# The first pair of experts loaded straight into the staging area: a two-layer decoder step with a mixture of experts on one core

## The chip, the core and the metric

The kernel runs on one core of one Trainium2 chip. The metric is the device time of one execution in microseconds. One execution of each kernel is taken by the hardware profiler; its own time is given beside its span.

## What is computed

One inference step of a decoder with two layers, over 592 rows (16 learned rows, 512 prompt rows, 8 x 8 new rows) of 1024 values in fp32. Each layer is a token mixer (a short gated convolution in layer 0, a Conformer convolution in layer 1), a normalisation, a mixture of experts, and a normalisation:

```
g    = argmax(softmax(x @ rg_w + rg_b))                  # one of 4 groups
w, e = top_2(softmax((x @ re_w + re_b)[group g]))        # two of its 8 experts
hid  = silu(x @ w_gate[e]) * (x @ w_up[e])               # 1024 -> 256, 32 experts
out  = sum over the two experts of  gate * (hid @ w_down[e])      # 256 -> 1024
x    = layer_norm(ALPHA * x + out)
```

Each expert's weights are 3 MB (gate, up and down, 1 MB each), 100.7 MB for the 32 experts of one layer. With 592 rows there are 1184 pairs of a row and an expert. From the inputs the router gives the 32 experts of layer 0 between 13 and 81 rows, and those of layer 1 between 1 and 192; no expert is without rows.

## The kernel before, in words

**Tiles and duos.** The pairs are sorted by expert into tiles of 64 rows, and each expert begins a new tile. Two tiles in a row make a duo, which fills the 128 rows of one product. With the rows that the router gives there are 34 tiles, 17 duos, in layer 0 and 38 tiles, 19 duos, in layer 1. Most experts have one tile; in layer 0 two experts have two, in layer 1 two have two and two have three. They stand in the middle of the order: the first five experts come first (they are loaded before the routing is known), then those with 32 rows and more by number, then the others from many rows to few.

**The ring.** The weights come from HBM into a ring of five slots, one expert in a slot (gate, up and down). The place of an expert in this order is its rank; rank r lies in slot r mod 5. SP issues all these transfers in order of rank (`load_expert`, line 500). Ranks 0 to 4 are experts 0 to 4 and need no routing: rank 0 is issued during the mixer, ranks 1 and 2 when the output projection has read its weights from their slots (`proj_done`), rank 3 likewise, rank 4 when the normalised rows are stored. For each later rank SP waits until the rank two places before has landed and passes that on (`weights_ready`), then until the slot's former expert is copied out by its last tile (`wait_gate_up_copied`, `wait_down_copied`, lines 520 and 524), then issues three transfers. A rank whose expert has no rows is issued with a condition that is false.

**The staging area.** The products don't read the ring. VectorE copies gate and up of both experts of a duo into `w_gu` (`copy_gu`, line 1840, in four pieces) and ScalarE copies down into `w_dn` (`copy_dn`, line 714). These areas overlap what the mixer and its output projection use. For the first duo both copies run as soon as the routing table is there, and VectorE goes on with the second duo's copies piece by piece as PE finishes the first duo's pieces; only then does it multiply (`multiply(0)`). In the loop the order on VectorE is: multiply, copy of the turned hid, gate and up of the next duo, copy of y.

**The duo on the engines.** GpSimd gathers the duo's rows from `x_rows_dram` by an index that the routing made (`load_x`, line 1017) and scatters the results (`store_y`). PE turns the rows (`turn_x`, line 1347), multiplies by gate and up (`gate_up`, line 1355), turns hid (`turn_hid`, line 1385) and multiplies by down (`down`, line 1370). PE goes on to gate and up of the next duo while the results are copied.

**The routing.** VectorE works out the picks (`route`, line 1699), PE counts and ranks them with small matmuls (`rank`, line 1309), VectorE makes positions, the index of the gather (`ids_ready`) and the table `tab` (`tab_ready`). Its scratch tiles lie in `work`, which overlaps the staging area in part. The first gather is issued right after the index is there.

The SP program of a layer, with the wait that lets a slot go:

```
for part in (down, gate_up) if down_first else (gate_up, down):
    if upto is not None:
        if part is down:
            wait_down_copied(layer, upto)
        else:
            wait_gate_up_copied(layer, upto)
    for dst, src in part:
        sp.dma_start(dst, src, **cond).then_inc(slot_loaded[r % SLOTS], 16)
```

Of the kernel before, what the change touches and what calls it, by code (L numbers as in the profile page):

```python
# [14 lines left out]
P = 128  # L15
# [5 lines left out]
def build_decoder_step(nc, x_prompt, x_sample, state_a, state_b, meta, sc_w_in, sc_conv_w, sc_w_out,  # L21
# [41 lines left out]
    EARLY = SLOTS  # L63
    SHARED, H_SLOT = SLOTS - 2, SLOTS - 1
# [4 lines left out]
    with ExitStack() as ctx:  # L69
# [56 lines left out]
        before16 = sb("before16", [P, P], BF16)  # L126
        pick16 = sb("pick16", [P, NT, E], BF16)
# [132 lines left out]
        r_e = work[:, 0:6 * NT * EG].rearrange("p (i t e) -> p i t e", t=NT, e=EG)  # L260
        r_pick = work[:, 512:512 + NT * E].rearrange("p (t e) -> p t e", e=E)
        r_pos = work[:, 1024:1024 + 2 * NT * E].rearrange("p (i t e) -> p i t e", t=NT, e=E)
        r_over = work[:, 1536:1536 + E * CAP].rearrange("p (e i) -> p e i", i=CAP)
        ahead = work[:, 0:3 * E].rearrange("p (i e) -> p i e", e=E)
        over_col = work[:, 3 * E:3 * E + CAP]
# [3 lines left out]
        assert NT * P + 2 * NT * NDUO <= 1536 and 3584 + 2 * NT * NDUO <= WORK  # L269
# [53 lines left out]
        weights_ready = sem("weights_ready")  # L323
        mixer_slots_used = sem("mixer_slots_used")
# [111 lines left out]
        def record(engine, s, first=0, n=2):  # L436

            return nc.values_load_multi_w_load_instructions(tab[0:1, bass.ds(2 * s + (T_RECORD + first), n)],
                                                            engines=(engine,), min_val=0, max_val=E - 1)[1]
# [21 lines left out]
        def _(sp):  # L461
# [37 lines left out]

            def load_expert(layer, r, which=None, upto=None):  # L500
# [4 lines left out]
                e, cond = which or (r, {})  # L505
# [132 lines left out]
        def _(act):  # L638
# [67 lines left out]
            def experts(l):  # L706
# [17 lines left out]
                def body(s, first=False, final=False):  # L724

                    if not first:
                        copy_dn(s, record(mybir.EngineType.Activation, s), first)
# [7 lines left out]
                act.sem_inc(dn_ready[l], 1)  # L735
# [1321 lines left out]
```

## Time and profile before

| | |
|---|---|
| median of 3 runs | 1159.44 us (1156.75 to 1164.37) |
| profiled execution | 1156.13 us, span 1154.4 us |
| PE busy | 1012.5 us (88%) |
| VectorE, ScalarE, GpSimd busy | 632.8, 350.9, 242.3 us |
| moved | 289.24 MB, mean 251 GB/s |
| chain that ended last | PE 45%, DMA 26%, VectorE 18% |
| gate and up, PE (L1365) | 1152 matmuls, 268.8 us |
| copies of gate and up, VectorE (L1846, L1847) | 144 + 144, 689 and 686 ns each |
| copies of down, ScalarE (L720, L721) | 72 + 72, 1044 and 1042 ns each |

The span is what the profile covers, from the first to the last instruction; the profiled execution's own time includes some 2 us around it. Busy shares are means over stages with different limits, so a stage is read from its own stretch. The expert stage of layer 0 runs from the gather at 272.5 us to the last down products, which begin at 528.40, that of layer 1 from 849.1 to those at 1111.50.

### The profile page before, as it was taken

The page shows a single profiled execution, that of the slowest core. Times are in us where ns is not written, and L with a number is a line of the kernel's source. Part 1 is how long each engine was busy: PE and PEld are TensorE (multiplying, and loading weights), DVE is VectorE, ACT ScalarE, POOL GpSimd, SP SyncE. Part 2 cuts the span into 40 slices and gives each one's busy share as a digit, 9 for nine tenths or more (in the row PEclk, how much of TensorE's full clock was granted, in tenths as well). Part 3 has the DMA queues.
Part 4 walks back from the last instruction along what each step waited for, and adds up shares of the span by engine and source line. Part 5 has one row for each costly group of instructions (what it writes and reads, how often), then busy time and mean ns, then how long its engine had stood idle before and what let it go on. Part 6 is the DMA issues. An engine that isn't in the chain of part 4 may idle for free.

```text
span 1154.4 us, 16917 instructions
## 1 busy us (share of the span) xinstructions
PE 1012.5 (88%) x5509; PEld 622.2 (54%) x5509; DVE 632.8 (55%) x1148; ACT 350.9 (30%) x512; POOL 242.3 (21%) x374
## 2 busy tenths in 40 slices
PE   6999998973998798879999999989749999998787
PEld 6999997852333232324577777748523333333232
DVE  3323236556454454432739999795564564563427
ACT  3232225112343343330321122471123443442320
POOL 5344443001122121113410132000011212211130
PEclk9999999995999899999999999999959999999899
DMA  9452202069999999986713333500699998999955
GB/s 287 138 179 74 74 3 109 37 242 375 369 410 415 406 407 404 410 329 268 258 41 116 106 112 93 172 14 37 252 365 402 419 413 329 365 419 403 384 193 194
DMA packets 74782, 289.24 MB, mean 251 GB/s; under 512 B 15435, under 2 KB 33983, under 8 KB 48959
## 3 DMA queue, kind: packets, MB, share of 16 engines
q1 hardware_dynamic: 58312, 242.63, 54.2%
q0 software_dynamic: 12320, 26.51, 7.0%
q10 hardware_dynamic: 4103, 19.47, 4.6%
q8 instruction: 30, 0.49, 0.2%
q14 instruction: 17, 0.14, 0.0%
HBM read 279.01 MB, written 28.63 MB: 267 GB/s over the span
## 4 chain that ended last, share of the span: by engine, by line
PE 45%; DMA 26%; DVE 18%; SPq 4%; issue 3%; ACT 2%; DVEq 0%; ACTq 0%; POOL 0%; POOLq 0%
PE ps L1166 13%; DMA ring<-in_moe_w_down_dram 13%; DMA ring<-in_moe_w_up_dram 9%; PE ps L1365 9%; PE ps L1193 9%; DVE arena L1986 4%; DVE ring L1986 4%; PE ps L1380 4%; PE ps L1285 3%; SPq L518 2%; PE ps L1180 1%; PE ps L1351 1%; DMA arena<-x_rows_dram,now 1%; PE ps L1234 1%; DMA ring<-in_x_sample_dram 1%
## 5 line engine op out<-in xcount | busy, mean ns | idle before, releaser
L1365 PE MATMUL ps<-arena 128*64 128x512 f32 x1152 | 268.8, 621 | 36.1 <-DVE arena L1847 33.9
L1365 PEld LDWEIGHTS ps<-arena 128*64 128x64 f32 x1152 | 86.4, 143 | 213.5 <-issue 159.8
L1846 DVE COPY arena<-ring 128x1024 f32 x144 | 99.2, 689 | 108.1 <-SPq L600 44.9
L1380 PE MATMUL ps<-arena 128*64 128x512 f32 x576 | 131.5, 598 | 21.2 <-DVE arena L1863 21.2
L1180 PE MATMUL ps<-arena,ring 128*128 128x296 f32 x512 | 128.7, 413 | 2.3 <-SPq L536 1.5
L1166 PE MATMUL ps<-hT_hi,w_hi 128*128 128x296 f32 x384 | 115.2, 300 | 2.2 <-POOL w_lo L1000 1.6
L720 ACT COPY arena<-ring 128x1024 f32 x72 | 75.1, 1044 | 136.3 <-PE ps L1380 53.4
L1166 PE MATMUL ps<-hT_lo,w_hi 128*128 128x296 f32 x384 | 115.3, 300 | 0.0
L1166 PE MATMUL ps<-hT_hi,w_lo 128*128 128x296 f32 x384 | 114.9, 299 | 0.0
L1180 PEld LDWEIGHTS ps<-arena,ring 128*128 128x128 f32 x512 | 96.9, 190 | 32.7 <-issue 1.9
L1847 DVE COPY arena<-ring 128x1024 f32 x144 | 98.8, 686 | 0.0
L1859 DVE TENSOR_TENSOR arena<-arena,ps 128x256 f32<-128x256 f32 x36 | 15.2, 421 | 132.5 <-ACT arena L731 132.5
L1380 PEld LDWEIGHTS ps<-arena 128*64 128x64 f32 x576 | 39.3, 136 | 88.6 <-issue 87.2
L1000 POOL TENSOR_TENSOR w_lo<-ring,w_hi 128x512 fp32r<-128x512 f32 x48 | 64.0, 1334 | 94.4 <-ACT w_hi L675 94.3
L721 ACT COPY arena<-ring 128x1024 f32 x72 | 75.0, 1042 | 0.0
L1166 PEld LDWEIGHTS ps<-hT_hi,w_hi 128*128 128x128 f32 x384 | 72.9, 190 | 2.5 <-ACT w_hi L675 2.4
L1012 POOL COPY now<-xidx 128x1 uint32 (+1 forms) x36 | 6.7, 185 | 320.9 <-DVE xidx L1814 202.2
L1166 PEld LDWEIGHTS ps<-hT_lo,w_hi 128*128 128x128 f32 x384 | 72.7, 189 | 0.0
L1166 PEld LDWEIGHTS ps<-hT_hi,w_lo 128*128 128x128 f32 x384 | 72.7, 189 | 0.0
L731 ACT ACTIVATE arena<-ps 128x256 f32<-128x256 f32 x36 | 13.8, 384 | 181.9 <-PE ps L1365 181.9
L1986 DVE SCALAR_TENSOR_TENSOR ring<-arena,cvec,ring 128x592 f32<-128x592 f32 x82 | 68.8, 839 | 0.0
L675 ACT CAST w_hi<-ring 128x512 fp32r<-128x512 f32 x48 | 29.7, 621 | 115.7 <-PE ps L1166 109.0
(295 smaller groups left out, 1428.0 us busy)
## 6 DMA issues: line engine op xcount, KB each, us to landing
ring<-in_moe_w_gate_dram SPq DMA_DIRECT2D x64, 1024.0 KB, 8.2
ring<-in_moe_w_up_dram SPq DMA_DIRECT2D x64, 1024.0 KB, 10.4
ring<-in_moe_w_down_dram SPq DMA_DIRECT2D x64, 1024.0 KB, 10.9
ring<-in_sc_w_in_dram SPq DMA_DIRECT2D x12, 1024.0 KB, 11.9
ring<-y_rows_dram ACTq DMA_DIRECT2D x6, 1024.0 KB, 7.2
ring<-in_cf_w_pw_dram SPq DMA_DIRECT2D x4, 1536.0 KB, 15.6
ring<-in_sc_w_out_dram SPq DMA_DIRECT2D x2, 2048.0 KB, 7.8
x_rows_dram<-ring ACTq DMA_DIRECT2D x8, 512.0 KB, 3.0
```

What stands on the lines that cost most here:

```text
L720: nc.scalar.copy(w_dn[:, 0, k, :], down_chunk(ranks[0], k).rearrange("p s n -> p (s n)"))
L721: nc.scalar.copy(w_dn[:, 1, k, :], down_chunk(ranks[1], k).rearrange("p s n -> p (s n)")).then_inc(dn_ready[l], 1)
L1000: nc.gpsimd.tensor_tensor(w_lo[:, i % 2], raw_chunk(p, c), w_hi[:, i % 2].bitcast(F32), ALU.subtract).then_inc(w_lo_ready, 1)
L1166: last = nc.tensor.matmul(ps[:, pair + a, 0:HALF], w[:, i % 2, kc, :], x[:, k, a * HALF:(a + 1) * HALF], start=(k == 0 and w is w_hi and x ...
L1180: last = nc.tensor.matmul(ps[:, pair + a, 0:HALF], w, hT[:, k, a * HALF:(a + 1) * HALF], start=(k == 0), stop=(k == C - 1))
L1193: last = nc.tensor.matmul(ps[0:n, 2 * (t % 2) + half, :], x[:, j, columns(t)], w, start=(j == 0 and i == 0), stop=(j == C - 1 and i == 2))
L1285: last = nc.tensor.matmul(ps[0:n, bank + half, :], gate_y[t][c][0:n, 0:n], picked[t][0:n, at:at + DH], start=False, stop=(c == 1))
L1365: ins = nc.tensor.matmul(ps[own, B_GU, :], xT_e[:, k, own], w_gu[:, x, c, i * 2 * F:(i + 1) * 2 * F], start=(k == 0), stop=(k == C - 1))
L1380: ins = nc.tensor.matmul(ps[own, B_Y + half, :], hidT[:, k, own], w_dn[:, x, k, half * DH:(half + 1) * DH], start=(k == 0), stop=(k == FK ...
L1846: nc.vector.tensor_copy(as_gu(w_gu[:, 0, c, :]), gu_chunk(ranks[0], c))
L1847: nc.vector.tensor_copy(as_gu(w_gu[:, 1, c, :]), gu_chunk(ranks[1], c)).then_inc(gu_ready[l], 1)
L1986: ins = nc.vector.scalar_tensor_tensor(out=out, in0=src, scalar=cf_tap(k, j), in1=out, op0=ALU.mult, op1=ALU.add)
```

## The change

The first duo becomes the first 64 rows of experts 0 and 1. Their weights are loaded straight into the staging area (`w_direct` for gate and up, laid out as they come from HBM, and `w_dn`), by six transfers that SP issues ahead of rank 2, when the output projection is over. The ring begins with expert 2, so its first five ranks are experts 2 to 6. Experts 0 and 1 stand last in the ring's order; they are loaded there only if they have more than 64 rows. The routing subtracts the first 64 rows of the two experts from the counts (matmuls with `less16`) and shifts positions accordingly. VectorE and ScalarE copy nothing for the first duo; the second duo's gate and up are copied after the first duo's products have all read the area, and the copy stands behind `multiply(0)` and `copy_hidT(0)`. The routing's scratch tiles move to other places in `work`. In the matmuls of the first duo the moving operand is read in two pieces of 256 values instead of one of 512. The diff, cut to its core:

```diff
...
+w_direct = arena[:, 0:at].rearrange("p (x u k f) -> p x u k f", x=DIRECT, u=2, k=C)
...
+assert at <= ARENA - WORK + 1024
...
+    def load_direct(layer):
...
+        for e in range(DIRECT):
+            for u, w in enumerate((w_gate, w_up)):
+                sp.dma_start(w_direct[:, e, u], w[layer, e].rearrange("(p k) f -> p k f", k=C)).then_inc(direct_gu[layer], 16)
+        for e in range(DIRECT):
+            sp.dma_start(w_dn[:, e], w_down[layer, e].rearrange("(p k) d -> p k d", k=FK)).then_inc(direct_dn[layer], 16)
...
     def load_expert(layer, r, which=None, upto=None):
...
-        e, cond = which or (r, {})
+        e, cond = which or (r + DIRECT, {})
...
     def wait_gate_up_copied(layer, upto):
...
-        sp.wait_ge(gu_ready[layer], NCH * ((upto + 1) // 2) + 1)
+        sp.wait_ge(gu_ready[layer], NCH * ((upto + 1) // 2) + (NCH + 1))
...
     def wait_down_copied(layer, upto):
...
-        sp.wait_ge(dn_ready[layer], FK * ((upto + 1) // 2) + 1)
+        sp.wait_ge(dn_ready[layer], FK * ((upto + 1) // 2) + (FK + 1))
...
     def wait_copied(layer, upto):
...
+                if rank == 2:
+                    load_direct(layer)
...
-        def copy_dn(s, ranks, first):
+        def copy_dn(s, ranks):
...
             for k in range(FK):
-                if not first:
-                    act.wait_ge(dn_used[l], FK * s + (k - FK + 2))
+                act.wait_ge(dn_used[l], FK * s + (k - FK + 2))
...
-        act.sem_inc(dn_ready[l], 1)
-        copy_dn(0, record(mybir.EngineType.Activation, 0), True)
+        act.sem_inc(dn_ready[l], FK + 1)
...
         for t in range(NT):
+            nc.tensor.matmul(ps[:, B_RANK, t * E:(t + 1) * E], ones16[:], less16[:], start=True, stop=False)
...
-                                 pick16[:, u, :], start=(u == 0), stop=(u == t))
+                                 pick16[:, u, :], start=False, stop=(u == t))
+        nc.tensor.matmul(ps[0:E, B_RANK, (NT + 1) * E:(NT + 1) * E + 1], less16[:], ones16[:, 0:1], start=True, stop=False)
...
-                             start=(u == 0), stop=(u == NT - 1))
+                             start=False, stop=(u == NT - 1))
+        nc.tensor.matmul(ps[:, B_RANK, NT * E:(NT + 1) * E], ones16[:], less16[:], start=True, stop=False)
...
-                                    start=(u == 0), stop=(u == NT - 1))
+                                    start=False, stop=(u == NT - 1))
...
         def gate_up(s, first):
...
-            if not first:
+            if first:
+                pe.wait_ge(direct_gu[l], 16 * 2 * DIRECT)
+            else:
...
             for c in range(NCH):
-                pe.wait_ge(gu_ready[l], NCH * s + (c + 2))
+                if not first:
+                    pe.wait_ge(gu_ready[l], NCH * s + (c + 2))
...
-                        ins = nc.tensor.matmul(ps[own, B_GU, :], xT_e[:, k, own],
-                                               w_gu[:, x, c, i * 2 * F:(i + 1) * 2 * F],
-                                               start=(k == 0), stop=(k == C - 1))
+                        w = w_direct[:, x, :, k, :] if first else w_gu[:, x, c, i * 2 * F:(i + 1) * 2 * F]
+                        out = ps[own, B_GU, :]
+                        if first:
+                            out = out.rearrange("p (u f) -> p u f", u=2)
+                        ins = nc.tensor.matmul(out, xT_e[:, k, own], w, start=(k == 0), stop=(k == C - 1))
...
         def down(s, first):
...
-            if not first:
+            if first:
+                pe.wait_ge(direct_dn[l], 16 * DIRECT)
+            else:
...
             for k in range(FK):
-                pe.wait_ge(dn_ready[l], FK * s + (k + 2))
+                if not first:
+                    pe.wait_ge(dn_ready[l], FK * s + (k + 2))
...
-        nc.vector.memset(cnt[:, 2, 0:EARLY], 1.0)
-        nc.vector.tensor_scalar(cnt[:, 2, EARLY:E], ps[:, B_RANK, NT * E + EARLY:(NT + 1) * E], 0.0, None, ALU.is_gt)
+        tt(cnt[:, 2, :], ps[:, B_RANK, NT * E:(NT + 1) * E], least_row[:, 0:E], ALU.is_gt)
...
+        nc.vector.scalar_tensor_tensor(out=shift_row, in0=order[:, 0, 0:DIRECT], scalar=-float(R),
+                                       in1=least_row[:, E:E + DIRECT], op0=ALU.mult, op1=ALU.add)
...
+        step(nc.vector.scalar_tensor_tensor(out=shifts, in0=rankp[:, :, 0:DIRECT], scalar=0.0,
+                                            in1=shift_row.unsqueeze(1).to_broadcast([P, NT, DIRECT]),
+                                            op0=ALU.is_lt, op1=ALU.mult))
+        step(tt(r_pos[:, 0, :, 0:DIRECT], r_pos[:, 0, :, 0:DIRECT], shifts, ALU.add))
...
-        step(nc.vector.tensor_copy(posi[:], posf[:].rearrange("p c t -> p (c t)")))
+        step(nc.vector.tensor_scalar(posi[:], posf[:].rearrange("p c t -> p (c t)"), float(DIRECT * R), None, ALU.add))
...
     def experts(l):
...
-        def copy_gu(s, ranks, first):
+        def copy_gu(s, ranks):
...
             for c in range(NCH):
-                if not first:
-                    dve.wait_ge(gu_used[l], NCH * s + (c - NCH + 1))
+                dve.wait_ge(gu_used[l], NCH if s is FIRST_DYNAMIC else NCH * s + (c - NCH + 1))
...
-        dve.sem_inc(gu_ready[l], 1)
-        copy_gu(0, record(mybir.EngineType.DVE, 0), True)
+        FIRST_DYNAMIC = 1
+        dve.sem_inc(gu_ready[l], NCH + 1)
...
-        copy_gu(1, record(mybir.EngineType.DVE, 1), False)
+        ranks = record(mybir.EngineType.DVE, FIRST_DYNAMIC)
...
+        copy_gu(FIRST_DYNAMIC, ranks)
...
-            copy_gu(s + 1, record(mybir.EngineType.DVE, s + 1), False)
+            copy_gu(s + 1, record(mybir.EngineType.DVE, s + 1))
...
```

## Rows read from the trace of the kernel before

**Rows 1.** The page, part 2: GB/s moved in 40 equal slices of the span.

```profile
GB/s 287 138 179 74 74 3 109 37 242 375 369 410 415 406 407 404 410 329 268 258 41 116 106 112 93 172 14 37 252 365 402 419 413 329 365 419 403 384 193 194
```

**Rows 2.** The chain in order of time (start us, us, what), at both first duos.

```profile
272.51 7.60 DMA arena<-x_rows_dram,now
...
283.23 9.79 PE ps L1365 x32
...
849.09 6.54 DMA arena<-x_rows_dram,now
```

**Rows 3.** Stretches: us, busy by engine, granted clock, DMA share, GB/s.

```profile
250.16:304.00 53.84, 27.02 (x163) 12.85 (x165) 32.52 (x104) 13.78 (x17) 5.82 (x12) 0.68 0.95 377
304.00:325.00 21.00, 19.81 (x100) 8.10 (x98) 10.65 (x18) 8.52 (x10) 4.25 (x9) 1.00 0.97 378
325.00:434.00 109.00, 95.92 (x456) 37.23 (x454) 52.20 (x84) 40.43 (x47) 22.61 (x48) 0.97 1.01 411
...
960.00:1000.00 40.00, 38.22 (x188) 15.14 (x186) 22.98 (x38) 17.77 (x21) 8.52 (x18) 1.00 0.84 319
1000.00:1095.00 95.00, 81.98 (x376) 30.75 (x374) 44.45 (x71) 33.68 (x39) 18.48 (x39) 0.95 1.01 404
```

**Rows 4.** Instructions in time, SP's queue: start us, us, what (idle before, releaser).

```profile
250.16 0.33 SPq L518 DMA_DIRECT2D ring<-in_moe_w_gate_dram  x1
...
294.79 0.33 SPq L518 DMA_DIRECT2D ring<-in_moe_w_gate_dram  x1
...
989.76 0.33 SPq L518 DMA_DIRECT2D ring<-in_moe_w_gate_dram  x1
```

**Rows 5.** The same view, ScalarE: copies of down.

```profile
300.89 1.04 ACT L721 COPY arena<-ring 128x1024 f32 x1
...
500.50 1.04 ACT L720 COPY arena<-ring 128x1024 f32 x1 [5.79 <-SPq L536]
...
516.34 1.05 ACT L720 COPY arena<-ring 128x1024 f32 x1 [5.14 <-SPq L536]
...
1085.00 1.04 ACT L720 COPY arena<-ring 128x1024 f32 x1 [6.80 <-SPq L536]
...
1100.88 1.04 ACT L720 COPY arena<-ring 128x1024 f32 x1 [3.05 <-SPq L536]
```

**Rows 6.** The same view, VectorE: copies of gate and up, and of hid.

```profile
275.23 0.70 DVE L1846 COPY arena<-ring 128x1024 f32 x1 [1.64 <-issue]
...
279.45 0.69 DVE L1847 COPY arena<-ring 128x1024 f32 x1
...
295.38 0.42 DVE L1863 COPY arena<-ps 128x256 f32<-128x256 f32 x1 [0.59 <-PE ps L1389]
...
976.23 0.68 DVE L1847 COPY arena<-ring 128x1024 f32 x1
...
988.72 0.68 DVE L1847 COPY arena<-ring 128x1024 f32 x1
...
1001.30 0.69 DVE L1847 COPY arena<-ring 128x1024 f32 x1
```

**Rows 7.** The same view, PE: hid of the first duo turned.

```profile
294.84 0.50 PE L1389 MATMUL ps<-ident,arena 128*128 128x128 f32 x2 [0.75 <-DVE arena L1859]
```

**Rows 8.** The same view, the routing's small steps on VectorE and PE.

```profile
260.68 0.32 PE L1320 MATMUL ps<-pick,ones 128*128 128x32 bf16 x5
...
265.57 0.17 DVE L1772 CAST posi<-posf 128x10 uint32<-128x10 f32 x1
265.78 0.17 DVE L1774 TENSOR_SCALAR posh<-posi 128x10 uint32<-128x10 uint32 x1
```

**Rows 9.** Line 1019, the gathers: issue to landing; all 36, at 295.06, at 970.76.

```profile
DMA to landing us min/median/max: 6.1/8.4/9.2
...
DMA to landing us min/median/max: 8.4/8.4/8.4
...
DMA to landing us min/median/max: 6.1/6.1/6.1
```

More of the change, by code:

```diff
@@ L63, in build_decoder_step @@
     EARLY = SLOTS
+    DIRECT = 2
+    IN_PLACE = slice(DIRECT, DIRECT + EARLY)
     SHARED, H_SLOT = SLOTS - 2, SLOTS - 1
@@ L259, in build_decoder_step @@
         rb_k = pick[:].rearrange("p c t e -> p (c t e)")[:, 0:C * (G + E)].rearrange("p (k g) -> p k g", k=C)
-        r_e = work[:, 0:6 * NT * EG].rearrange("p (i t e) -> p i t e", t=NT, e=EG)
-        r_pick = work[:, 512:512 + NT * E].rearrange("p (t e) -> p t e", e=E)
+        r_e = work[:, 3840:3840 + 6 * NT * EG].rearrange("p (i t e) -> p i t e", t=NT, e=EG)
+        r_pick = work[:, 4096:4096 + NT * E].rearrange("p (t e) -> p t e", e=E)
         r_pos = work[:, 1024:1024 + 2 * NT * E].rearrange("p (i t e) -> p i t e", t=NT, e=E)
         r_over = work[:, 1536:1536 + E * CAP].rearrange("p (e i) -> p e i", i=CAP)
-        ahead = work[:, 0:3 * E].rearrange("p (i e) -> p i e", e=E)
-        over_col = work[:, 3 * E:3 * E + CAP]
+        ahead = work[:, 4256:4256 + 3 * E].rearrange("p (i e) -> p i e", e=E)
+        over_col = work[:, 4256 + 3 * E:4256 + 3 * E + CAP]
+        shift_row = work[:, 4368:4368 + DIRECT]
+        shifts = work[:, 4376:4376 + NT * DIRECT].rearrange("p (t e) -> p t e", e=DIRECT)
+        assert 3840 + 6 * NT * EG <= 4096 and 4256 + 3 * E + CAP <= 4368 and 4376 + NT * DIRECT <= WORK
         r_low = nc.alloc_sbuf_tensor_at("r_low", [P, 2 * NT, P], BF16, offset=base + 4 * (ARENA - WORK + 2048))
@@ L268, in build_decoder_step @@
         r_here = work[:, 3584:3584 + 2 * NT * NDUO].rearrange("p (i n) -> p i n", n=NDUO)
-        assert NT * P + 2 * NT * NDUO <= 1536 and 3584 + 2 * NT * NDUO <= WORK
+        assert NT * P + 2 * NT * NDUO <= 1536 and 3584 + 2 * NT * NDUO <= 3840
         LOW_IDS = 5
@@ L323, in build_decoder_step @@
         weights_ready = sem("weights_ready")
+        direct_gu = [sem(f"direct_gu{l}") for l in range(DEPTH)]
+        direct_dn = [sem(f"direct_dn{l}") for l in range(DEPTH)]
         mixer_slots_used = sem("mixer_slots_used")
@@ L436, in record @@
         def record(engine, s, first=0, n=2):
-            return nc.values_load_multi_w_load_instructions(tab[0:1, bass.ds(2 * s + (T_RECORD + first), n)],
+            return nc.values_load_multi_w_load_instructions(tab[0:1, bass.ds(2 * s + (T_RECORD + first - DIRECT), n)],
                                                             engines=(engine,), min_val=0, max_val=E - 1)[1]
@@ L726, in body @@
                     if not first:
-                        copy_dn(s, record(mybir.EngineType.Activation, s), first)
+                        copy_dn(s, record(mybir.EngineType.Activation, s))
                     act.wait_ge(gu_used[l], NCH * s + NCH)
@@ L1681, in cut_ids @@
                 nc.vector.memset(base_row[:], 0.0)
-                nc.vector.memset(weight_col, float(E))
-                nc.vector.memset(base_col, 0.0)
-                step(nc.vector.memset(least_col, 0.0))
-                nc.vector.memset(weight_row[:, 0:EARLY], 0.0)
-                nc.vector.memset(base_row[:, 0:EARLY], float(E * 2 * T))
-                nc.vector.memset(weight_col[0:EARLY], 0.0)
-                nc.vector.memset(base_col[0:EARLY], float(E * 2 * T))
-                step(nc.vector.memset(least_col[0:EARLY], 1.0))
+                nc.vector.memset(less16[:, 0:DIRECT], -float(R) / P)
+                nc.vector.memset(less16[:, DIRECT:E], 0.0)
+                step(nc.vector.memset(least_row[:], 0.0))
+                nc.vector.memset(weight_row[:, IN_PLACE], 0.0)
+                nc.vector.memset(base_row[:, IN_PLACE], float(E * 2 * T))
+                nc.vector.memset(least_row[:, E:E + DIRECT - 1], -float(R))
+                step(nc.vector.memset(least_row[:, IN_PLACE], -1.0))
+                own = ident[0:E, IN_PLACE]
+                step(nc.vector.tensor_reduce(least_col, own, AX, ALU.add))
+                nc.vector.tensor_scalar(weight_col, least_col, -float(E), float(E), ALU.mult, ALU.add)
+                step(nc.vector.tensor_scalar(base_col, least_col, float(E * 2 * T), None, ALU.mult))
                 nc.vector.tensor_tensor(base_row[:], base_row[:], iota_n[:, 0:E], ALU.subtract)
@@ L1818, in route @@
                 dve.wait_ge(cols_ready, layer + 1)
-                step(nc.vector.tensor_scalar(begun, evens[0:1, :], tiles, None, ALU.is_lt))
+                step(nc.vector.tensor_scalar(begun, evens[0:1, :], float(DIRECT), tiles, ALU.subtract, ALU.is_lt))
                 step(nc.vector.tensor_reduce(duos, begun, AX, ALU.add))
```

2 lines of the change are left out of this document (added).

## The prediction

> **What bounds the kernel now.** I read the page's rows over the span first: the bytes per slice show two plateaus of some 400 GB/s, and both are the expert stages, one for each layer [rows 1]. The chain in order of time then shows how each stage begins: the gather of the first duo's rows lands, and gate and up follow [rows 2]. The stretches show what holds the stage after that [rows 3]. In layer 0 from 325 us on the transfers run at 411 GB/s and do not rise above it, while PE is busy 95.9 of 109 us: the DMA engines are full, and the stage ends when their bytes are through. In layer 1 the order of the tiles matters: experts with two or three tiles come in the middle, the ring is full, and the rate falls to 319 GB/s in 960 to 1000, where PE is busy 38.2 of 40 us; then come single tiles, and the DMA is full again (404 GB/s). So layer 0 is bound by bytes from its first transfers on, with what was lost early never given back, and layer 1 by bytes from the moment when the ring stops being full. How long the last transfers take is read from ScalarE's copies, which begin as soon as a duo's weights are there: the last two transfers move them from 500.50 to 516.34 in layer 0 and from 1085.00 to 1100.88 in layer 1, 15.8 and 15.9 us for two experts [rows 5].
>
> **What is removed and added.** From the inputs I worked out the routing: experts 0 and 1 get 53 and 32 rows in layer 0, 53 and 10 in layer 1, all under 64. So the first duo takes them whole, ring ranks 30 and 31 are not wanted, and 17 and 19 duos stay 17 and 19. The bytes stay the same as well: 32 experts. What changes is when the transfers may run.
>
> Routing: VectorE gets two more steps on the path to the gather and a short instruction beside them. Such a small step takes 0.21 us from start to start (265.57 to 265.78), so 0.5 us; the swap of one memset and one compare for one compare is nothing. PE gets seven more small matmuls; five of that kind take 0.32 us, so 0.4 us [rows 8]. Together 0.9 us for each layer, all of it ahead of the gather. The constants laid during the first mixer stand where VectorE waits for PE: nothing, and at most some tenths if that cover fails.
>
> Gather of the first duo: now 7.60 and 6.54 us [rows 2]. It will run beside a longer backlog of weights. The median of all 36 gathers is 8.4 us, the longest 9.2 [rows 9]. I take the median, as most gathers run beside full engines: +0.8 in layer 0, +1.9 in layer 1; bounds nothing and +1.6 or +2.7. Here a rule speaks for a gain: VectorE's copies of the first duos start at 275.23 and end at 280.14, just while the gather is under way [rows 6], and they disappear. But the gather issued at 295.06, with no such copy on VectorE until it landed, took 8.4 us, and the one at 970.76, with copies beside it to 976.23 and on, took 6.1 [rows 6, 9]. The Trainium skill (SBUF — State Buffer, "SBUF: two separate sides") says that VectorE's fp32 copies within SBUF lock GpSimd out of writing descriptors, so that the gather would become faster; the trace does not show it (6.1 us beside copies, 8.4 without), and I go by the rows.
>
> First duo on PE: the product now waits on VectorE behind the copies of the next duo, and the transposes of hid start 0.75 us late; that goes [rows 7]. That the moving operand of the first duo lies in two pieces instead of one I cost at nothing; if each of its 32 matmuls cost half of the 9.79 us [rows 2] once more, that would be 5 us for each layer, which I keep for the range. The direct transfers, issued from 250.16 on ahead of everything, are 6.3 MB, 15 us at 411 GB/s, and land by about 268, before the first products at 283.23: no wait. SP is held by six issues of 0.33 us and more [rows 4], some 3 us; behind them stand ranks 2 to 4 alone, which the engines cannot take earlier.
>
> PE's chain at the first duo so moves by 0.9 + 0.8 - 0.75 = +0.95 us in layer 0 and 0.9 + 1.9 - 0.75 = +2.05 in layer 1.
>
> **What moves: when the ring comes free.** Now both engines copy ranks 0 and 1 away before the first products: VectorE from 275.23 to 280.14 [rows 6]. So the ring reloads at once, and by 304 rank 7's gate and up are under way as well (issued 294.79) [rows 4]. After the change the first ring duo is the second duo. Its gate and up need the whole area that the first duo reads, and VectorE takes the copy behind copy_hidT of the first duo, which ends at 295.80: 296.75 with the shift, plus 4.9 us for eight copies, is 301.7. ScalarE's copies of the second duo now end at 301.93, so 302.9 [rows 5, 6]. Nothing can be reloaded before about 303. The gate and up of the second duo are not late on PE by it, since its down products and the first copies run side by side, as in every later duo.
>
> Layer 0 in bytes: from 250.16 to 304 the engines now move 377 x 53.84 = 20.3 MB [rows 3], among them five experts (ranks 2 to 6) and 2.1 MB of rank 7. After it they have five experts to move as well (0, 1 and ranks 2 to 4), the same rows, but not the 2.1 MB: their 18.2 MB are through at 250.16 + 18.2 / 0.411 = 294.4, and then they stand still until about 303 or 304. So at 304 the change is 2.1 MB behind, 5.1 us (4.1 if the reload's bytes flow at 303 at once, 6.1 if a microsecond after 304). It regains what the ring of before loses in 304 to 325, where it runs at 378: (1 - 378/411) x 21 = 1.7 us; bounds 0 and 1.7. As the engines are full from there to the end, **layer 0: +5.1 - 1.7 = +3.4 us**.
>
> Layer 1: there the ring is full before the tail in any case, so the early pause is absorbed. Rank 19 goes into the slot of tile 20 and is issued at 989.76, when tile 20's copies end (the last begins at 988.72) [rows 4, 6]. After the change tile 20 belongs to one duo later: the last copy of that begins at 1001.30, 12.6 us later. Against that two transfers fewer follow: 15.9 us [rows 5]. **Layer 1: 12.6 - 15.9 + 2.05 = -1.3 us** (rounded). Bounds: -15.9 if the slot were free as early as now, +2 if nothing of the two transfers were gained.
>
> **The sum** is +3.4 - 1.3 = +2.1 us. The profiled execution took 1156.13 us (span 1154.4): 1158.2. The median of the runs stands 3.3 us above it, so I forecast 1161.5 us: no change that a measurement can tell (1%, 11.6 us, is what it can).
>
> **Rivals.**
> *The head start is kept (faster).* Seven experts instead of five are there at the start, and if the reload went on without the pause, the stage would be two transfers shorter in each layer: 15.8 + 15.9 = 31.7 us, 1128. For it: the engines are full later, so bytes moved early count. Against it: the engines are nearly full early already (377 of 411), and the slots come free at 303, not at 280. It decides if the reload starts before 294.4. Chance 0.08.
>
> *The copies held the gather.* If a gather loses the time of VectorE's copies beside it, 4.9 us in layer 0 and about 4.2 in layer 1, the first duo starts earlier: layer 0 3.4 - 0.8 - 4.9 = -2.3, layer 1 -1.3 - 1.9 - 4.2 = -7.4, together 1150. The two gathers of [rows 9] speak against it. This is the result of the Trainium skill's rule named above. Chance 0.05, within 1%.
>
> *The gather stands behind the backlog (slower).* If the first gather's packets were served after the weights that are queued, it would land when the backlog ends, 294.4 instead of about 282: +12 us in layer 0, all of it paid as a longer pause, and with the same backlog as much in layer 1: 1161.5 + 24 = 1185. It decides from about 5 us of delay in each layer. Against it: no gather took over 9.2 us, though most run with one to two experts queued. Chance 0.06.
>
> *The unwanted ranks are moved all the same* (the change does not do what it says). Two transfers more in each layer, behind the last wanted one and ahead of h's reload: between nothing and 31.7 us, up to 1193. No skipped transfer is in this trace, as all 32 experts have rows. Chance 0.03.
>
> **How the numbers follow.** Forecast within 1%: 0.71, with the gather rule 0.76. Faster by over 1%: 0.08 and 0.02 for smaller pauses than I see, 0.10. Slower: 0.06, 0.03, and 0.05 for a strided operand or a longer pause that add up, 0.14. The range leaves out the first rival, the third and the fourth, 0.17, and takes in the bounds: below, layer 0 at 0 with the gather's rule, 1150; above, the longer pause (+1), the two gathers at their longest (+1.6) and most of the operand's 2 x 5 us, 1172.
>
> **What would show it.** Right: transfers into the staging area from about 251, engines empty between about 294 and 303 in layer 0, the first reload issued at about 303; the last weights of layer 0 some 3 us later and those of layer 1 about a microsecond earlier than now; gathers of about 8.4 us; no issue time worth naming at ranks 30 and 31. Wrong: a reload before 294, a first gather under 5 or over 10 us, gate and up of the first duo over 10 us, or a layer 1 in which the rate never falls in the middle.

## The result and the profile after

The changed kernel takes 1165.71 us (median of 18 runs, 1160.52 to 1169.43) against 1157.93 us for the kernel before (18 runs): a ratio of 1.0067, 95% interval 1.0054 to 1.0080, or 7.8 us more. The forecast was 1161.5 us, within 1%, in a range of 1150 to 1172. The time is inside the range and the class is the one foretold; the rise is nearly four times the 2.1 us of the sum, and the two terms of the layers both missed. That the time came out only 4.2 us above the forecast is luck in part: the forecast was built on the median of the first three runs, 1159.44 us, 1.5 above that of all 18. And "no change that a measurement can tell" did not hold: the interval leaves out 1.

The profiled execution took 1166.5 us, with a span of 1164.9. I divide both spans at the same events: the issue of each layer's first gather and the start of gate and up of each layer's last duo.

| us | before | after | difference |
|---|---|---|---|
| start to first gather, layer 0 | 272.51 | 273.51 | +1.0 |
| first gather to last duo, layer 0 | 245.31 | 250.53 | +5.2 |
| last duo to first gather, layer 1 | 331.27 | 332.91 | +1.6 |
| first gather to last duo, layer 1 | 253.28 | 254.33 | +1.05 |
| last duo of layer 1 to the end | 52.00 | 53.65 | +1.65 |

The third line is code that the change does not touch, but for the routing; in the ten further kernels below it took 330.0 to 333.5 us, so its 1.6 us can be scatter between executions. In the last line the last duo's gate and up took 8.78 us at a granted clock of 0.81 where they took 7.09 at 1.00. In the ten further kernels they took 7.09 us in two and 8.5 to 10.1 in eight; with one trace of before it stays open whether the change brings this. The difference of the two profiled executions is 10.4 us; that of before was 1.8 us under its median and that of after 0.8 over it, which leaves the 7.8.

Three readings carry what follows. First the chain in order of time (start us, us, what), at the first duo of each layer of the changed kernel:

```profile
273.51 9.43 DMA arena<-x_rows_dram,now
282.99 1.99 PE ps L1373 x8
285.00 1.02 ACT arena L732
286.06 8.64 PE ps L1394 x32
...
856.95 8.63 DMA arena<-x_rows_dram,now
```

The gathers take 9.43 and 8.63 us where they took 7.60 and 6.54 [rows 2]. Behind the landing, 3.1 us pass to the first product, as before. The 32 products with the split operand take 8.64 us, no longer than the 9.79 of [rows 2].

Second the stretches (us, busy by engine, granted clock, DMA share, GB/s):

```profile
250.16:294.00 43.84, 15.95 (x122) 8.68 (x122) 20.89 (x87) 4.61 (x7) 2.97 (x6) 0.61 0.99 408
294.00:304.00 10.00, 9.48 (x48) 3.77 (x46) 7.01 (x11) 5.29 (x6) 2.43 (x6) 1.00 0.11 30
304.00:325.00 21.00, 19.81 (x100) 8.14 (x98) 9.63 (x17) 7.72 (x10) 4.99 (x10) 1.00 0.99 397
325.00:434.00 109.00, 91.64 (x420) 34.42 (x418) 50.75 (x82) 39.48 (x46) 19.78 (x42) 0.94 1.01 410
434.00:510.00 76.00, 63.28 (x288) 23.69 (x286) 33.55 (x54) 26.62 (x31) 14.12 (x30) 0.94 1.01 400
...
870.00:880.00 10.00, 9.48 (x42) 3.58 (x40) 1.08 (x3) 1.40 (x2) 0.46 (x3) 0.85 0.66 271
880.00:890.00 10.00, 10.00 (x48) 3.18 (x46) 5.91 (x9) 3.89 (x4) 2.71 (x4) 1.00 0.38 112
...
960.00:1000.00 40.00, 38.22 (x188) 15.13 (x186) 23.06 (x38) 18.18 (x22) 8.54 (x18) 1.00 1.00 405
1000.00:1014.00 14.00, 13.40 (x68) 5.25 (x66) 8.34 (x14) 6.06 (x7) 2.84 (x6) 1.00 0.94 363
```

The DMA engines are full until 294, stand nearly still for ten microseconds (30 GB/s) and are full again: the pause that the forecast describes, and its like in layer 1. By 304 they have moved 408 x 43.84 + 30 x 10 = 18.2 MB, against 377 x 53.84 = 20.3 [rows 3]. In 434 to 510 the kernel before ran faster:

```profile
434.00:510.00 76.00, 61.56 (x282) 22.61 (x278) 34.01 (x54) 25.41 (x29) 12.73 (x27) 0.96 1.01 409
```

Third the instructions in time (start us, us, engine, line and what; in brackets the idle time before and its releaser): first reload on SP's queue, PE at duo 5 of layer 1, rank 19, and ScalarE's copies of the last weights in each layer.

```profile
303.11 0.38 SPq L537 DMA_DIRECT2D ring<-in_moe_w_down_dram  x1
...
522.56 1.04 ACT L740 COPY arena<-ring 128x1024 f32 x1 [3.94 <-SPq L555]
...
935.34 1.08 PE L1394 MATMUL ps<-arena 128*64 128x512 f32 x4 [1.64 <-DVE arena L1884]
...
1013.60 0.33 SPq L537 DMA_DIRECT2D ring<-in_moe_w_gate_dram  x1
...
1109.81 1.04 ACT L740 COPY arena<-ring 128x1024 f32 x1 [4.16 <-SPq L555]
```

The last weights are 6.2 us later in layer 0 (522.56 against 516.34) and 8.9 in layer 1 (1109.81 against 1100.88 [rows 5]); counted from that layer's gather the latter is 1.1 us. Rank 19 is issued 23.84 us later than at 989.76 [rows 4]: one duo, 12.55 us, as foretold, and 11.3 us by which PE's chain is late there. In that chain stands something new: before the first product of duo 5 of layer 1 PE waits for weights just copied.

### The profile page after: what moved, and what is told of

It reads as the page before. It is cut to its first block, busy times and chain, and to the rows that moved or that the text cites. A ratio compares the mean times of both kernels' runs of the same rounds, so it can differ in the third digit from the quotient of the medians.

```text
span 1164.9 us, 16891 instructions
## 1 busy us (share of the span) xinstructions
PE 1017.3 (87%) x5523; PEld 624.2 (54%) x5523; DVE 623.2 (53%) x1138; ACT 343.1 (29%) x504; POOL 243.4 (21%) x374
## 4 chain that ended last, share of the span: by engine, by line
PE 43%; DMA 28%; DVE 17%; SPq 4%; issue 3%; ACT 2%; POOL 0%; ACTq 0%; DVEq 0%; POOLq 0%
DMA ring<-in_moe_w_down_dram 14%; PE ps L1185 13%; PE ps L1212 9%; DMA ring<-in_moe_w_up_dram 8%; PE ps L1394 7%; DVE arena L2024 4%; DVE ring L2024 4%; PE ps L1410 3%; PE ps L1304 3%; DMA y_rows_dram<-arena,now 2%; SPq L537 2%; DMA arena<-x_rows_dram,now 2%; PE ps L1199 2%; PE ps L1373 1%; PE ps L1253 1%
## 5 line engine op out<-in xcount | busy, mean ns | idle before, releaser
L1883 DVE COPY arena<-ring 128x1024 f32 x136 | 93.8, 690 | 91.9 <-SPq L621 63.3
L740 ACT COPY arena<-ring 128x1024 f32 x68 | 71.0, 1044 | 105.9 <-SPq L621 50.5
L1884 DVE COPY arena<-ring 128x1024 f32 x136 | 93.1, 685 | 0.0
L741 ACT COPY arena<-ring 128x1024 f32 x68 | 70.9, 1042 | 0.0
L1031 POOL COPY now<-yidx 128x1 uint32 x36 | 6.5, 181 | 276.1 <-DVE arena L1890 276.1
## 6 DMA issues: line engine op xcount, KB each, us to landing
ring<-in_moe_w_up_dram SPq DMA_DIRECT2D x64, 1024.0 KB, 10.4
```

Source lines behind the costliest of these rows:

```text
L740: nc.scalar.copy(w_dn[:, 0, k, :], down_chunk(ranks[0], k).rearrange("p s n -> p (s n)"))
L741: nc.scalar.copy(w_dn[:, 1, k, :], down_chunk(ranks[1], k).rearrange("p s n -> p (s n)")).then_inc(dn_ready[l], 1)
L1883: nc.vector.tensor_copy(as_gu(w_gu[:, 0, c, :]), gu_chunk(ranks[0], c))
L1884: nc.vector.tensor_copy(as_gu(w_gu[:, 1, c, :]), gu_chunk(ranks[1], c)).then_inc(gu_ready[l], 1)
```

## The experiments

All are edits of the changed kernel. Each ratio is to the kernel before, timed on the same chip. Where a stage is given, it is the time from the issue of the layer's first gather to the start of gate and up of its last duo, worked out from each trace like lines 2 and 4 of the table above.

| kernel | median, us (before) | ratio, 95% interval | gathers, us | layer 0 | layer 1 |
|---|---|---|---|---|---|
| before | 1157.93 | 1 | 7.60, 6.54 | 245.3 | 253.3 |
| after | 1165.71 (1157.93) | 1.0067 (1.0054 to 1.0080) | 9.43, 8.63 | 250.5 | 254.3 |
| e1: no unwanted ranks | 1165.10 (1157.16) | 1.0087 (1.0058 to 1.0116) | 9.33, 8.69 | 249.7 | 254.3 |
| e2: gather first, both layers | 1162.57 (1157.16) | 1.0043 (1.0011 to 1.0075) | 4.23, 4.14 | 246.2 | 255.9 |
| e3: later reload, layer 0 | 1171.82 (1157.16) | 1.0137 (1.0093 to 1.0181) | 9.37, 8.55 | 259.3 | 254.2 |
| e4: later reload, layer 1 | 1171.83 (1157.16) | 1.0132 (1.0085 to 1.0178) | 9.68, 8.62 | 249.8 | 262.7 |
| e5: earlier reload | 1162.48 (1157.13) | 1.0052 (1.0025 to 1.0078) | 9.29, 8.75 | 249.3 | 251.0 |
| e6: e5, hold in layer 1 | 1166.74 (1157.13) | 1.0096 (1.0070 to 1.0122) | 9.53, 4.29 | 249.7 | 258.2 |
| e7: e8, but hold in layer 0 | 1162.56 (1159.24) | 1.0031 (1.0014 to 1.0049) | 4.40, 9.06 | 250.5 | 251.7 |
| e8: e6, waits reordered | 1165.53 (1159.24) | 1.0057 (1.0037 to 1.0077) | 9.61, 4.36 | 247.2 | 255.6 |
| e9: e5, hold and usual order in layer 0 | 1159.22 (1158.69) | 1.0000 (0.9981 to 1.0019) | 4.26, 8.71 | 247.4 | 252.2 |
| e10: gather first, layer 0 | 1160.78 (1158.69) | 1.0021 (1.0002 to 1.0041) | 4.12, 8.51 | 246.7 | 253.4 |

A hold is a wait that keeps ranks 2 to 4 back until the first gather has landed.

A stage that two kernels share tells the scatter: layer 0 of after, e1 and e4 (249.7 to 250.5), of e2 and e10 (246.2 and 246.7); layer 1 of after, e1, e3 and e10 (253.4 to 254.3), of e5 and e9 (251.0 and 252.2). So a microsecond between two stages says little. A traced execution can also stand away from its kernel's median: that of e5 took 1157.00 us, the shortest of nine and 5.5 under, that of e8 is 4.6 under, that of e7 3.0 over.

**e1, no unwanted ranks.**

```diff
-                    load_expert(layer, r, wanted(r), upto)
-                    given[r % SLOTS] += 48
```

> The changed kernel, without the last two issues of the ring in each layer: ranks 30 and 31, which no tile uses. In the traces of before and after they stand as issues of SyncE of 0.2 to 0.3 us per queue and the DMA queues' packets and bytes are the same in both kernels, while the page's bytes read from HBM rose by 12.6 MB, which is what their twelve transfers would be if they were moved. Theory (skipped transfers move nothing): the time is that of the changed kernel, within 1.5 us, and the last rank that is used lands as early after its issue as before. Rival (they are moved after all, beside the last weights that are used): 12.6 MB at about 400 GB/s is up to 31 us of transfer; what of it lies ahead of the last used weights comes back, some 3 to 10 us below the changed kernel, and the bytes read from HBM fall by 12.6 MB.

Nothing came back, and layer 1 takes what it took. Moved and read, first of after, then of e1 (the page, parts 2 and 3):

```profile
DMA packets 74782, 289.24 MB, mean 248 GB/s; under 512 B 15435, under 2 KB 33983, under 8 KB 48959
HBM read 291.59 MB, written 28.63 MB: 275 GB/s over the span
```

```profile
DMA packets 74782, 289.24 MB, mean 249 GB/s; under 512 B 15435, under 2 KB 33983, under 8 KB 48959
HBM read 279.01 MB, written 28.63 MB: 265 GB/s over the span
```

Packets and bytes of the queues are the same; the figure of bytes read from HBM counts the twelve transfers that did not run. The rival of the unwanted ranks falls.

**e2, the gather first.**

```diff
                             load_direct(layer)
+                            sp.wait_ge(x_loaded[layer], 16)
```

> The changed kernel, with one wait more in both layers: after the six transfers of the first duo's weights SyncE waits for the gather of the first rows to land before it issues ranks 2 to 4. In the changed kernel that gather takes 9.5 us in layer 0 and 8.7 us in layer 1, beside a backlog of transfers, where before it took 7.6 and 6.5 us. Theory (the backlog of ranks 2 to 4 is what slows it): the gather takes 6 to 7 us, the first gate_up product starts 2 to 3 us earlier in each layer; in layer 0 the transfers' pause moves from 294 to 303 us to the time before the gather lands and is no longer in all, so that the last weights land up to 2 us earlier; sum 2 to 5 us below the changed kernel. Rival (the gather is slow for another reason, its own descriptors): the gather stays at 8.5 us or more, and the time is that of the changed kernel or above it by what the transfers lose, 0 to 6 us.

The chain of e2, and PE at duo 5 of layer 1:

```profile
272.02 4.23 DMA arena<-x_rows_dram,now
...
848.52 4.14 DMA arena<-x_rows_dram,now
```

```profile
926.75 1.12 PE L1395 MATMUL ps<-arena 128*64 128x512 f32 x2 [5.44 <-DVE arena L1885]
```

With no weights beside it a first gather takes 4.1 to 4.4 us, in every kernel that holds them; beside them it takes 8.5 to 9.7. The backlog costs it some 5 us. In layer 0 the hold moves the pause to where it helps, and 4.3 us come back. In layer 1 the product starts 4.5 us earlier after the gather's issue, yet the wait at duo 5 grows to 5.44 us and the layer loses 1.5 (2.5 against the same code in e10): what is not moved ahead of the gather is missing there.

**e3 and e4, a later reload, in layer 0 and in layer 1.**

```diff
                 base = list(given)
+                if layer == 0:        # e4: layer == 1
+                    sp.wait_ge(hidT_ready[layer], 2)
```

> The changed kernel, with the ring's first reload in layer 0 held until TensorE has the second multiply of the first duo behind it, some 6 us later than now (about 309 instead of 303 us); layer 1 is left alone. Theory (layer 0 is bound by the bytes that its queues have moved, so each us of pause is a us at its end, but for what a faster stretch behind gives back): 4 to 6 us above the changed kernel, and the last weights of the layer land as much later. Rival (the pause is made up for by the full buffers, the rise of 7.8 us is from the gathers and the last duos): 0 to 1.5 us.

> The same hold as in the run before it, in layer 1 alone: the ring's first reload waits until about 892 instead of 886 us. Theory of the prediction (the early pause of layer 1 is absorbed, because TensorE is the slower side there and the ring is full when it ends): 0 to 1 us above the changed kernel. Rival, from the trace of after (the first reloaded ranks are already late there: TensorE waits 1.8 us for rank 9 at duo 5, so each us of pause more is a us of TensorE's chain): 4 to 6 us above the changed kernel, and the wait at duo 5 grows from 1.8 to 6 or 8 us.

The first reload of e3 on SP's queue; then that of e4 and PE there at duo 4, which is one duo before the wait of after:

```profile
311.80 0.38 SPq L537 DMA_DIRECT2D ring<-in_moe_w_down_dram  x1
```

```profile
892.87 0.35 SPq L537 DMA_DIRECT2D ring<-in_moe_w_down_dram  x1
...
923.98 1.12 PE L1396 MATMUL ps<-arena 128*64 128x512 f32 x2 [4.79 <-DVE arena L1886]
```

Counted from the gather, the reload is 10.4 us later in e3 and 9.2 in e4 (I had expected some 6). Layer 0 becomes 8.7 us longer, layer 1 8.4. By the stages a microsecond of pause so costs 0.84 us in layer 0 and 0.91 in layer 1. By the medians, 14.7 us over the kernel before in both instead of 7.8, it is 0.66 and 0.75. In layer 1 the forecast had it at nothing: its "absorbed" is refuted by either figure.

**e5, the reload early.** Two edits: one layout for all duos, so that VectorE copies the second duo's pieces while PE works on the first; and gate and up of two ranks issued ahead of their down.

```diff
-                                w = w_direct[:, x, :, k, :] if first else w_gu[:, x, c, i * 2 * F:(i + 1) * 2 * F]
+                                w = w_direct[:, x, :, k, :]
...
+                copy_gu(FIRST_DYNAMIC, ranks, range(NCH - 1))
                 multiply(0, True)
+                copy_gu(FIRST_DYNAMIC, ranks, range(NCH - 1, NCH))
                 copy_hidT(0)
-                copy_gu(FIRST_DYNAMIC, ranks)
...
+                for r in range(2):
+                    landed(r)
+                for only in ("gate_up", "down"):
+                    for r in range(2):
+                        load_expert(layer, r, wanted(SLOTS + r), known(r), only)
```

> The changed kernel, with what makes its reload late taken away. All duos keep their gate and up weights in the layout of the direct loads, so the second duo's can be copied in, piece by piece, as the first duo's products leave each piece (in the changed kernel the copies wait for all of them); and the ring's first reload issues gate and up of two ranks ahead of their down weights, which are copied last. Every gate_up product now reads its moving operand in two separate pieces. Theory (the pause between the backlog's end and the first reload is most of the loss in layer 0, and the stall at duo 5 in layer 1): the first reload is issued 8 to 10 us earlier, about 293 us in layer 0, and the pause shrinks from 9.5 to 1 to 3 us; at the share of 0.84 that the two holds passed on to the end of a layer, layer 0 ends 5 to 7 us earlier, and layer 1 2 us earlier, without its stall: 5 to 9 us below the changed kernel, about 1158, level with the kernel before. Rival (what the layers lack is not the pause but the rate at which the queues move, or the operand in two pieces is slower by rows): 0 to 3 us below the changed kernel, or above it, with a steady gate_up multiply longer than 7.04 us.

Stretches of e5:

```profile
290.00:295.00 5.00, 5.00 (x23) 1.56 (x20) 2.88 (x5) 0.09 (x1) 0.00 (x0) 0.94 0.43 174
295.00:300.00 5.00, 3.97 (x24) 2.02 (x25) 1.96 (x4) 1.76 (x3) 1.80 (x3) 1.00 0.32 93
300.00:310.00 10.00, 9.40 (x50) 3.80 (x48) 2.07 (x3) 4.82 (x6) 1.86 (x6) 1.00 1.01 404
310.00:320.00 10.00, 10.00 (x48) 3.37 (x48) 6.04 (x9) 3.89 (x5) 2.36 (x4) 1.00 0.77 298
```

Layer 1 loses its wait at duo 5 and falls to 251.0, 2.3 us under the kernel before: the forecast's sum for it gives 2.2 from the gather on (12.6 - 15.9 + 1.15). The same code in e9 has no wait there either and takes 252.2, 1.1 under, so the agreement is in part chance. Layer 0 gains hardly anything: the reload is issued 24.7 us after the gather instead of 29.6, 4.9 earlier and not 8 to 10, and the pause parts in two, 93 GB/s before 300 and 298 in 310 to 320. The two ranks that come earlier fill the two places that are free; the next is free when the second duo is done, as before. Theory half held: the wait goes, but the median is only 2.4 us nearer to the kernel before than that of the changed kernel (5.4 over it instead of 7.8), which is the rival's size. The rival's slower product is not there; the operand in two pieces costs nothing: 592 ns is the median of all 1152 products, as in after, where it lies in one piece but for the first duos.

**e6 and e8, e5 with ranks 2 to 4 of layer 1 held.** e8 differs from e6 in that the wait for a landing stands before each rank's issue.

```diff
                             load_direct(layer)
+                            if layer == 1:
+                                sp.wait_ge(x_loaded[layer], 16)
...
-                for r in range(2):        # e8 only
-                    landed(r)
                 for only in ("gate_up", "down"):
                     for r in range(2):
+                        if only == "gate_up":        # e8 only
+                            landed(r)
                         load_expert(layer, r, wanted(SLOTS + r), known(r), only)
```

> The kernel of the run before it, with ranks 2 to 4 of layer 1 held until the first gather has landed. In the run that held them in both layers of the changed kernel the gather fell to about 4.7 us in either layer and the first product of layer 1 started 4 to 5 us sooner after its issue, but TensorE then waited 5.4 us for rank 9 at duo 5, since the reload was as late as ever. Theory (with the reload issued earlier the ring is ahead at duo 5, so the quicker gather is kept): 3 to 5 us below the run before it, some 1153 to 1156 us, which would be under both kernels. Rival (the queues, idle for about 9 us while they are held, fall behind, and layer 1 waits for its weights at duo 5 or later): within 1.5 us of the run before it, with a stall at duo 5 or 6 of 2 us or more.

> The kernel that held ranks 2 to 4 in layer 1 (e6), which was 4 us slower than the one with the pieces alone, with the one edit that the first reload waits for the landing of one ranked expert before each of its two ranks, not for both ahead of the first. In e6 the copies were over at 872 us, ranks 3 and 4 landed at 876.2 and 886.4, and the reload was issued at 888.6: the queues had little to move from 886 to 891. Theory (that order is what cost e6 its time): the reload is issued at about 878, the rate does not fall below 350 GB/s between 880 and 890, some 1.9 MB or 4.7 us come back, layer 1 takes 252 to 255 us from its gather to its last duo instead of 258.2, and the time is 1160 to 1164 us. Rival (the hold itself costs them, 9 us without transfers ahead of the gather's landing in a layer that lacks bytes at duo 5): 256 us or more, and 1165 us or more.

SP's queue in e6, rank 4 and then the first reload:

```profile
868.84 0.33 SPq L539 DMA_DIRECT2D ring<-in_moe_w_gate_dram  x1
...
888.62 0.35 SPq L539 DMA_DIRECT2D ring<-in_moe_w_gate_dram  x1
```

e6 came out 4.3 us over e5, where the theory had it 3 to 5 under and the rival within 1.5. Its reload waited for the late rank 4. With the wait mended the reload is issued at 874.05, the rate between 880 and 890 is 405 GB/s, and layer 1 falls from 258.2 to 255.6: 2.6 of the 7.2 us that e6 lost to e5. The other 4.6 (3.3 against the layer 1 of e9) are the hold's own. So both theories of e8 hold a part, 1165.53 us lies with the rival's times, and holding in layer 1 does not pay.

**e7, e9 and e10, the hold in layer 0.** e7 is e8 with `layer == 0`; e9 takes the split order in layer 1 alone and the ring's usual order in layer 0; e10 is e2 with the hold in layer 0 alone.

```diff
+                            if layer == 0:
+                                sp.wait_ge(x_loaded[layer], 16)
...
+                if layer == 0:        # e9 only
+                    for r in range(SLOTS):
+                        landed(r)
+                        load_expert(layer, r, wanted(SLOTS + r), known(r))
+                else:
...
```

> Both cures, each in the layer where its trace was the better one: the kernel with the pieces (e5), in layer 0 with ranks 2 to 4 held until the first gather has landed. One more edit: the first reload waits for the landing of one ranked expert before each of its two ranks, not for both ahead of the first. From the issue of the first gather to the first product of the last duo layer 0 took 245.3 us in the kernel before, 250.5 in the changed kernel, 246.2 with the hold (e2) and 249.3 with the pieces (e5); layer 1 took 253.3, 254.3, 255.9 and 251.0. Theory (the two gains add up, since one is at the start of layer 0 and the other in layer 1): 246 and 251, with the routing's 0.9 us twice: 1157 to 1159 us, 4 to 5 below e5 and level with the kernel before, within 2 us. Rival (the hold costs layer 0 more bytes than it gives back once the reload is no longer late): layer 0 at 249 or more, and 1162 or more in all.

> The kernel with the pieces (e5), where layer 0 has the hold of ranks 2 to 4 and the ring's usual order of issue, and layer 1 has no hold and the first reload with gate and up ahead of down. In the run before (e7) layer 0 had the hold and the split order together and took 250.5 us from its first gather to its last duo instead of 246: the second rank's gate and up were issued at 308.2, both down weights at 311 to 314, the next rank at 322.9, and TensorE waited at duos 4 and 5. Theory (the split order cost e7 what the hold gave): layer 0 takes 246 to 247.5 us, layer 1 251 to 252, and the time is 3 us below e7's, level with the kernel before within 2 us. Rival (with the pieces layer 0 cannot gain from the hold): layer 0 at 249 or more, the ratio to the kernel before stays at 1.003 or above.

> The changed kernel with the hold of ranks 2 to 4 in layer 0 alone (e2 held them in both layers and stood 5.4 us above the kernel before, 2.4 below the changed one). Theory (in layer 0 the hold only moves the pause to where it frees the gather, and gains 4.3 us; in layer 1 it cost 1.5 us at duo 5, more than the gather gave): layer 0 at 246 to 247 us from the first gather to the last duo, layer 1 at 254 to 255, and 3 to 5 us below the changed kernel, a ratio to the kernel before of 1.002 to 1.004. Rival (the hold gains in both layers alike): the ratio is that of e2, 1.0043, or above it.

SP's queue in e7, the reload of layer 0:

```profile
298.86 0.36 SPq L539 DMA_DIRECT2D ring<-in_moe_w_gate_dram  x1
...
308.18 0.34 SPq L539 DMA_DIRECT2D ring<-in_moe_w_gate_dram  x1
...
311.15 2.83 SPq L539 DMA_DIRECT2D ring<-in_moe_w_down_dram  x2
322.85 0.33 SPq L539 DMA_DIRECT2D ring<-in_moe_w_gate_dram  x1
```

In e7 the second rank waits for a held one, both down weights wait behind it, and the next rank for them: layer 0 keeps 250.5. The rival's number came, by a cause that neither had named. With the usual order (e9) layer 0 takes 247.4 and layer 1 252.2, and the time is that of the kernel before, 3 us under e7. e10, one wait more than the changed kernel, stands 2.1 us over the kernel before instead of 7.8; its layer 1, without a hold, takes 253.4 where that of e2 took 255.9. By the medians the two cures add up, as e9's theory says: e10 and e5 gain 5.7 and 2.4 us, e9 7.3. The pieces with the usual order and no hold were not run. No version beats the kernel before.

Layer 0's account in bytes is shown by one stretch, 250 to 330 us, of before, after, e2 and e9:

```profile
250.00:330.00 80.00, 51.96 (x284) 22.62 (x285) 46.29 (x126) 24.34 (x29) 11.41 (x24) 0.79 0.96 381
```

```profile
250.00:330.00 80.00, 50.40 (x291) 22.26 (x290) 41.66 (x120) 20.46 (x25) 10.76 (x23) 0.79 0.88 359
```

```profile
250.00:330.00 80.00, 55.09 (x306) 24.11 (x306) 41.56 (x121) 21.86 (x27) 13.16 (x27) 0.81 0.91 371
```

```profile
250.00:330.00 80.00, 55.05 (x308) 24.28 (x307) 42.03 (x121) 20.84 (x26) 11.81 (x24) 0.81 0.90 367
```

After is 22 x 80 = 1.8 MB behind, 4.3 us at 411 GB/s; e2 and e9 are 0.8 and 1.1 MB behind, 1.9 and 2.7 us. The stage came out 4.4 to 5.2, 0.9 and 2.1 us longer. Elsewhere the account is rougher: e5, e6 and e8 moved 366, 370 and 371 GB/s there, 1.2, 0.9 and 0.8 MB behind or 2.9, 2.1 and 1.9 us, and their layer 0 came out 4.0, 4.4 and 1.8 us longer. The layer 0 of e6 and e8, without a hold in both, differs by 2.5 us though the reload comes only 0.3 us earlier after the gather in e8; what makes that difference is not shown.

## Why the prediction was right in class and wrong in size

- **Routing, +0.9 us a layer: nearly right, some 0.7 in layer 0.** From the last counting products to the gather it took 11.83 us (260.68 to 272.51 [rows 2, 8]); after, 12.30 (261.21 to 273.51), and PE's products ahead of them added 0.2.
- **Gather, +0.8 and +1.9: mis-sized in layer 0, 1.8 and 2.1 measured.** The median of 36 was the wrong row for the first gather: while that was under way the DMA engines moved 419 GB/s, 325 in the kernel before (420 and 323 in layer 1), and it took 1.0 and 0.2 us more than the median. The runs put the price of a full backlog at 5 us, 4.1 to 4.4 against 8.5 to 9.7; the kernel before paid 3.4 and 2.4 of it already. The third rival had the cause, a slow gather beside the backlog, and too high a price: the gather lands at 282.9, not with the backlog at 294. The Trainium skill (DMA: Bandwidth & Descriptors, "Queues, rings and completion order") says that each DMA engine goes round the queues that have work, a packet at a time; the traces agree, with a gather at about half its speed that does not come last.
- **VectorE's copies and the gather.** The copies beside the first gather are gone, and it became longer, 9.43 for 7.60. The Trainium skill (SBUF — State Buffer, "SBUF: two separate sides") says that VectorE's fp32 copies within SBUF lock GpSimd out of writing descriptors. The traces here do not decide it: whether such a lock holds some of the 7.60 us is open, as no run took the copies away at the same backlog. As a forecast that rival fell.
- **Transposes of hid, -0.75: right.** Between the end of gate and up and the first down product 1.96 us pass in layer 0 instead of 2.86.
- **Split operand, nothing: right** (e5).
- **Direct transfers: landed by 271, not 268**, and long before the 296.66 of the first down product.
- **Pause in layer 0, 294.4 to 303: right** to half a microsecond, and the 2.1 MB too. **What it costs, +3.4 us, was mis-sized:** 5.2 from the gather on, 6.2 at the last weights. Of the 1.7 us to be regained in 304 to 325 only 0.4 MB, 1.0 us, came, as the rate rose to 397 and not to 411. In 434 to 510 the engines then ran at 400 GB/s where they had run at 409, and lost 0.7 MB more. With 0.1 MB between 325 and 434 that makes 2.1 - 0.4 + 0.1 + 0.7 = 2.5 MB, 6.1 us at 411 GB/s: the delay of the last weights. The forecast's "full from there to the end" left that out. All eleven traces with the change show 399 to 405 GB/s in that stretch; the cause was not tried.
- **Layer 1, the early pause "is absorbed": wrong, and the step that failed.** The ring is full there only from the middle on. At duo 5 it still lives on what the start has brought: PE waits 1.64 us, and its lag behind the kernel before grows from 9.5 us at duo 4 (911.49 to 920.97) to 11.3 at duo 5 (924.05 to 935.34). The rate in 960 to 1000 is 405 GB/s instead of 319 [rows 3] and falls, to 363, only in 1000 to 1014; and a longer pause is paid (e4). From the gather on the layer came out 3.2 us over the forecast's sum, and the wait is 1.8 of them. Without the wait it came out at the sum (e5) and 1.1 us over it (e9).
- **Rank 19 a duo later, two transfers fewer: 12.55 us, as foretold; the saving was smaller.** Of the 3.3 us that the two were to give (15.9 - 12.6), 2.5 came from duo 14 to the last duo, 62.86 us instead of 65.32; in e5 and e9 it was 4.2 and 3.6.
- **Head start kept: fell.** The engines already ran near full rate, the direct loads only change which expert is moved first, and the staging area is no new place: before, it was filled by copies that VectorE and ScalarE made while PE waited for the gather, and ranks 0 and 1 had left their slots by the first products [rows 6]; the changed kernel lets none go before 303.

## What to carry to other kernels

A load that goes round a buffer brings nothing where the queues are full anyway and the copy that it saves stood in nobody's way; ask which place comes free later by it. A pause in a stage that is bound by bytes is a cost, here 0.7 to 0.9 us for each microsecond, even if a full buffer stands later in the stage: find the first product behind the pause whose weights land just in time. And a short transfer on the critical path is worth a quiet queue, if the quiet is put where a pause is due in any case.

## What the runs showed of the hardware

A gather of 128 rows took 4.1 to 4.4 us with no weights in flight and 8.5 to 9.7 us beside them (419 and 420 GB/s in the changed kernel). Twelve transfers whose condition was false cost 0.07 to 0.10 us of issue each in layer 0, moved no packet and no measurable time, and still stand with 12.58 MB in the page's bytes read from HBM.
